# Two transformer blocks in one launch: projections' last weight blocks taken token tile by token tile, early residual loads, and gate columns with the weights stationary

## The chip, the cores and the metric

The kernel runs on one core of a Trainium2 chip. The metric is the time of one execution on the device, in microseconds (us). The core's engines each run their own program in order: TensorE (PE, matmuls, and the loading of its stationary operand, PEld), VectorE (DVE), ScalarE (ACT), GpSimd (POOL) and SyncE (SP). SP and POOL here mostly issue DMAs; an engine waits on semaphores that others count up.

## The reference, cut to what matters

Everything is float32, 1024 tokens by 1024 channels. A first block mixes dilated attention and a convolution; a second one mixes a gated delta rule and a pooling; each is followed by a feed-forward layer. What the change touches is how each of the four halves ends, and the gate columns of the second block:

```
# first block
x = x + rms_norm(merged @ w_mix_out, g_post_mix)
x = x + rms_norm(swiglu_ffn(h, w_ffn_in, w_ffn_out), g_post_ffn)      # last product: hidden @ w_ffn_out

# second block; p = h @ w_in, 1024 tokens and 256 tokens of context
qkv   = silu(depthwise_conv(p[..., Q_OFF:Z_OFF], conv_qkv))
gates = dn_gates(p[..., GATE_OFF:POOL_OFF], a_log, dt_bias)            # 16 columns: 4 heads x (beta, decay) x 2 directions
o     = rms_norm(bidirectional_delta(...), o_norm) * silu(z)
x = x + gt1 * rms_norm(concat(o, pool_out) @ w_out, g_post_mix)
x = x + gt2 * rms_norm(conv_glu_ffn(hx, w_up, conv_ffn, w_down), g_post_ffn)
```

## The kernel before, in words

A `Plan` writes a list of steps in Python; the five engine programs then walk this one list, and each engine runs the part of a step that is its own, in the list's order. Nothing is reordered later. Each float32 operand is split into a high and a low part, so a product of two 128-deep operands is three matmuls (high by high, low by high, high by low). Buffers go round in rings: a slot is reused once the tokens noted for it have come.

**Weights.** They come in blocks of 128 x 1024 (two 128-deep pieces of 512 columns). `fetch` is one step: SP loads the block into a `raw` slot (3), ACT copies its high part `whi` (L1976), DVE subtracts for `wlo` (L2197), both into a slot of a split ring (5). A fetch waits until the block that used the slot before has been read. `prefetch` keeps up to four blocks ahead; since a fetch is a step of its own, its ACT and DVE parts stand in these engines' order at the place where the plan called it. In the first block's mix and feed-forward, blocks of another kind (context modulation, taken unsplit) are interleaved with the projections' blocks and take raw slots alone.

**The eight ends.** A projection back to 1024 channels (`project_rows`) takes 512 tokens (a half, four tiles of 128) and makes 1024 columns in two column halves c = 0, 1, each in four PSUM banks, one for a token tile. For a block of weights there are 24 matmuls: 6 for each tile, tile 0 to 3. So with c = 1 all four banks fill together, and the last block completes them one after the other. Then `add_residual` goes through the four tiles. Of one tile: POOL loads the residual rows x (L1734) into one of two slots and later stores the sum (L1736); ACT squares both banks with a running sum (L2074) and takes a root (L2077); DVE adds the sums (L2356), scales (L2358), takes the reciprocal (L2360), and twice multiplies a bank by it and the gain (L2366) and adds it to x (L2369). POOL's queue is load 0, store 0, load 1, store 1 and so on. There are eight such ends, two halves each of `mix_out` (L898), `ffn_out` and `down` (the two feed-forwards) and `w_out`; they are called ends 1 to 8 below, in the order of time: 1 and 2 `mix_out`, 3 and 4 `ffn_out`, 5 and 6 `w_out`, 7 and 8 `down`. End 8 is the end of the program. During c = 0 `pump` gives other work (`streams`, for example the norm of the next tiles) a turn; before c = 1 `finish_background` takes all that is left of it.

**What follows an end.** After ends 1, 2, 3 and 7 PE goes on with the next projection of rows or of columns; after 4 a new stage begins, with norms of stored rows; after 5 and 6 the second feed-forward's norm reads the stored rows again and PE transposes them (L1793, waiting for DVE's L2215).

**The gate columns.** In `second_projections`, after the twelve 128-column groups of q, k, v (each with a short convolution on DVE of five taps, L2425 and L2431, and a silu on ACT), step `dn_gates` makes 16 columns for 1024 tokens and 256 of context: for each of 10 token tiles 8 pieces of depth, 3 matmuls each. The tokens are the stationary operand (128 x 128), the 16 weight columns go through. DVE copies the bank to `gate_in` (L2454); `dgate` computes sigmoid and softplus of it; then PE does the last z columns. The convolution of the last group and a part of the pooling stood behind the gates on DVE.

Of the kernel before, what the change touches and what calls it, by code (L numbers as in the profile page):

```python
# [152 lines left out]
class Plan:  # L153
# [206 lines left out]

    def project_rows(self, name, x, k_all, x_ready, steps=1):

        out = {}
        for c in range(2):
            if c == 1:
                self.finish_background()
            held = [self.take() for _ in range(4)]
            for k0 in range(0, k_all, 2):
                block = self.weights_take(name)
# [12 lines left out]
    def add_residual(self, banks, source, target, gain, work, row_ready):  # L382

        stored = []
        for t in range(4):
            (b0, y0), (b1, y1) = banks[(t, 0)], banks[(t, 1)]
            src, loaded = source(t)
            i, x, x_free = work["x"].next()
            j, stat, stat_free = work["stat"].next()
            st = self.add("residual", "resid", act=3, dve=7, src=src, x=x, x_free=latest(x_free, loaded), sem=f"in_r{i}",  # L390
                          landed=self.count(f"in_r{i}", 16), junk=work["junk"], junk_free=latest(stat_free, work["junk_free"]),
                          stat=stat, y=[(self.bank[b0], y0), (self.bank[b1], y1)], gain=gain, row_ready=latest(row_ready),
# [7 lines left out]
            stored.append(token)  # L400
        return stored

# [381 lines left out]
    def first_mix_outputs(self, free):  # L784
# [80 lines left out]
        for half in range(2):  # L865
# [33 lines left out]
            banks = self.project_rows("mix_out", chunks(merged, KD), KD, m_ready, steps=3)  # L899
            m_free = [banks[(3, 1)][1]]  # L900
            stored += self.add_residual(
                banks, lambda t, half=half: (a["x"][0, half * HALF + t * P:half * HALF + (t + 1) * P, :], ()),
                lambda t, half=half: s["x1"][half * HALF + t * P:half * HALF + (t + 1) * P, :], gain, work, gain_ready)
        return stored
# [3 lines left out]
    def feed_forward(self, free, source, target, gain, shift, gain_ready, post_ready, conv_gate, names, spare=(), then=None):  # L908
# [26 lines left out]
        for half in range(2):  # L935
# [47 lines left out]
            elif then:  # L983
                self.streams = [[then([two.full], stored)]]
            banks = self.project_rows(names[2], hidden, KF, a_ready)
            a_free = [banks[(3, 1)][1]]
            stored += self.add_residual(
                banks, lambda t, half=half: source(half * HALF + t * P, P),
                lambda t, half=half: target(half * HALF + t * P), post, work, post_ready)
        return stored  # L990

# [34 lines left out]
    def second_projections(self, free, x2):  # L1026
# [89 lines left out]

        block = self.weights_take("dn_gates")
        b, bank_free = self.take()
        groups = []
        for t in range(NT + CT):  # L1120
            src, tok = (x[t // 4] if t < NT else c), slice(t % 4 * P, (t % 4 + 1) * P)
            terms = []
            for k in range(KD):
                terms += [(src[0][:, k, tok], block.hi[:, k, :]), (src[1][:, k, tok], block.hi[:, k, :]),
                          (src[0][:, k, tok], block.lo[:, k, :])]
            groups.append((self.bank[b][:, 16 * t:16 * t + 16], terms))
        st = self.add("dn_gates", "dgate", dve=1, groups=groups, bank_free=bank_free, full=self.full(b), w_ready=block.ready,
                      ready=ready, free=free, dst=self.gate_in[:, :, :].rearrange("p t c -> p (t c)"),
                      src=self.bank[b][:, 0:16 * (NT + CT)])
        self.weights_done(block, st.full)  # L1130
        self.release(b, st.dve_done)
        self.delta_gates(st.dve_done, free)
        project_z(1)
# [393 lines left out]
    def second_mix_outputs(self, free, o_sb, x2):  # L1527
# [54 lines left out]
        for half in range(2):  # L1582
            banks = self.project_rows("w_out", chunks(mix[half], KD), KD, ready[half], steps=3)
            stored += self.add_residual(
                banks, lambda t, half=half: (s["x2"][half * HALF + t * P:half * HALF + (t + 1) * P, :], x2),
                lambda t, half=half: s["x3"][half * HALF + t * P:half * HALF + (t + 1) * P, :], gain, work, gain_ready)
            if half == 0:
# [94 lines left out]
def pool_program(pool, plan, sems):  # L1682
    w = Once(pool, sems)
    for st in plan.steps:
# [42 lines left out]
        elif kind == "row_load":  # L1727
            for token in st.free:
                w.wait_ge(*token)
            pool.dma_start(st.dst, st.src).then_inc(sems[st.sem], 16)  # L1730
        elif kind == "residual":
# [44 lines left out]
def tensor_program(pe, plan, sems):  # L1776
# [19 lines left out]
    for st in plan.steps:  # L1796
# [55 lines left out]
        elif kind == "rows":  # L1852
# [3 lines left out]
            for t in range(4):  # L1856
# [5 lines left out]
                for n, (a, b) in enumerate(terms):  # L1862
                    done = pe.matmul(st.banks[t][:, :], a, b, start=st.first and n == 0, stop=st.last and n == len(terms) - 1)  # L1863
                done.then_inc(sems[st.sems[t]], 1)
        elif kind == "row_gain":
            w.wait_ge(*st.spread_done)
# [8 lines left out]
        elif kind == "dn_gates":  # L1875
            w.wait_ge(*st.w_ready)
            for token in latest(st.ready, st.bank_free):
                w.wait_ge(*token)
            for y, terms in st.groups:
                done = product(y, terms)  # L1880
            done.then_inc(sems[st.full[0]], 1)
# [83 lines left out]
def scalar_program(act, plan, sems):  # L1965
    w = Once(act, sems)
    for st in plan.steps:
# [151 lines left out]
        elif kind == "pool_mix":  # L2119
            w.wait_ge(*st.full)  # L2120
            act.activation(st.dst, st.y, ACT.Copy, scale=st.scale).then_inc(sems["pool_act"], 1)
        elif kind == "dgate":
            done = sems["dgate_act"]
# [64 lines left out]
def vector_program(dve, plan, sems):  # L2188
    w = Once(dve, sems)
    for st in plan.steps:  # L2190
# [253 lines left out]
        elif kind == "box_diff":  # L2444
# [4 lines left out]
            dve.tensor_tensor(st.u, st.inv, st.u, ALU.subtract).then_inc(sems["pool_dve"], 1)  # L2449
        elif kind == "dn_gates":  # L2450
            w.wait_ge(*st.full)
# [186 lines left out]
def chunks(parts, n):  # L2638

    return [(parts[0][:, k, :], parts[1][:, k, :]) for k in range(n)]  # L2640
# [218 lines left out]
```

## Time and profile before

| | |
|---|---|
| time, median of 3 runs (lowest, highest) | 4400.2 us (4393.33, 4401.87) |
| time of the profiled execution | 4398.07 us |
| its span | 4396.3 us |
| PE busy | 3743.4 us, 85% |
| DVE, ACT, POOL busy | 46%, 28%, 7% |
| mean granted TensorE clock | 0.905 of full speed |

The span is what the trace covers; 1.8 us of the profiled execution's time lie around it. A row of a timeline has the start, the duration, the engine, the line of the kernel, the operation, what is written and what is read, and in brackets how long the engine was idle before it and what ended that. A granted clock of 1.00 is TensorE's upper level of 2.4 GHz, 0.50 the lower one of 1.2 GHz.

### The profile page before, as it was taken

The numbers are of one execution on the slowest core, as the hardware profiler recorded it, in microseconds if no ns is written. First come the engines' busy times: TensorE is split into PE (matmuls) and PEld (weight loads), VectorE is DVE, ScalarE is ACT, GpSimd is POOL, SyncE is SP. The second block draws the span as 40 slices with busy tenths as digits, with TensorE's granted clock in tenths as the row PEclk, the third lists the DMA queues.
The fourth block names the chain that finished last, engine by engine and source line by source line (L and its number), as shares of the span: only waits on it lengthen the run. The fifth ranks groups of instructions, "written<-read, shape, count | busy, mean of one in ns | idle before, by whom it ended". The sixth has DMA issues, their size and how long they took to land. (4 is left out here: it accounts for less than half of the span.)

```text
span 4396.3 us, 44360 instructions
## 1 busy us (share of the span) xinstructions
PE 3743.4 (85%) x17999; PEld 3086.7 (70%) x17999; DVE 2013.1 (46%) x3454; ACT 1215.2 (28%) x1861; POOL 304.2 (7%) x384
## 2 busy tenths in 40 slices
PE   7798998999398999999996898338786679999997
PEld 5676877877276778878875777337775568877875
DVE  5655254254454432433344563446555544445542
ACT  3133233233323322322223221212111222223321
POOL 1000001000000000000000000024341000000000
PEclk9899999899699999999997996668887889999998
DMA  3411112111253433433333211211112322233322
GB/s 111 85 58 54 51 51 63 45 54 49 78 199 119 161 128 129 144 106 130 106 114 124 66 63 54 74 45 32 27 38 66 117 94 86 77 115 125 96 92 72
DMA packets 148719, 384.67 MB, mean 87 GB/s; under 512 B 46894, under 2 KB 49699, under 8 KB 148516
## 3 DMA queue, kind: packets, MB, share of 16 engines
q1 hardware_dynamic: 125204, 305.07, 21.2%
q0 software_dynamic: 23312, 76.77, 5.8%
q8 instruction: 143, 2.34, 0.2%
q14 instruction: 60, 0.49, 0.0%
HBM read 325.07 MB, written 56.69 MB: 87 GB/s over the span
## 5 line engine op out<-in xcount | busy, mean ns | idle before, releaser
L2197 DVE TENSOR_TENSOR wlo<-raw,whi 128x1024 fp32r<-128x1024 f32 (+1 forms) x421 | 504.0, 1202 | 973.7 <-ACT whi L1976 971.8
L1782 PE MATMUL bank<-half_hi,whi 128*128 128x512 f32 x1664 | 667.7, 401 | 29.8 <-DVE wlo L2197 16.1
L1782 PE MATMUL bank<-half_hi,wlo 128*128 128x512 f32 x1664 | 663.1, 399 | 0.0
L1782 PE MATMUL bank<-half_lo,whi 128*128 128x512 f32 x1664 | 662.3, 398 | 0.0
L1976 ACT ACTIVATE whi<-raw 128x1024 fp32r<-128x1024 f32 (+1 forms) x421 | 433.4, 1035 | 550.0 <-PE bank L1863 289.9
L1782 PE MATMUL bank<-h_hi,whi 128*128 128x512 f32 x1024 | 415.6, 406 | 3.0 <-DVE h_lo L2323 1.6
L1782 PE MATMUL bank<-h_hi,wlo 128*128 128x512 f32 x1024 | 409.5, 400 | 0.0
L1782 PE MATMUL bank<-h_lo,whi 128*128 128x512 f32 x1024 | 408.2, 399 | 0.0
L1782 PEld LDWEIGHTS bank<-half_hi,whi 128*128 128x128 f32 x1664 | 317.3, 191 | 104.2 <-DVE wlo L2197 17.4
L1782 PEld LDWEIGHTS bank<-half_lo,whi 128*128 128x128 f32 x1664 | 317.3, 191 | 73.8 <-issue 0.5
L1782 PEld LDWEIGHTS bank<-half_hi,wlo 128*128 128x128 f32 x1664 | 316.4, 190 | 71.9
L2264 DVE SCALAR_TENSOR_TENSOR conv<-u,vec,conv 128x1024 f32<-128x1024 f32 x240 | 307.8, 1283 | 6.3
L1863 PE MATMUL bank<-whi,a_hi 128*128 128x512 f32 x704 | 283.0, 402 | 12.4 <-issue 12.4
L1863 PE MATMUL bank<-wlo,a_hi 128*128 128x512 f32 x704 | 280.3, 398 | 0.0
L1863 PE MATMUL bank<-whi,a_lo 128*128 128x512 f32 x704 | 280.1, 398 | 0.0
L1782 PEld LDWEIGHTS bank<-h_hi,whi 128*128 128x128 f32 x1024 | 197.9, 193 | 47.6 <-issue 3.2
L1782 PEld LDWEIGHTS bank<-h_hi,wlo 128*128 128x128 f32 x1024 | 196.7, 192 | 43.9
L1782 PEld LDWEIGHTS bank<-h_lo,whi 128*128 128x128 f32 x1024 | 197.6, 193 | 41.8
L1863 PEld LDWEIGHTS bank<-whi,a_hi 128*128 128x128 f32 x704 | 133.7, 190 | 44.1 <-issue 13.4
L1782 PE MATMUL bank<-v,turned 128*128 128x65 f32 x560 | 100.8, 331 | 65.5 <-ACT turned L2033 65.0
L1863 PEld LDWEIGHTS bank<-wlo,a_hi 128*128 128x128 f32 x704 | 133.5, 190 | 32.3
L1863 PEld LDWEIGHTS bank<-whi,a_lo 128*128 128x128 f32 x704 | 133.8, 190 | 30.7
(366 smaller groups left out, 5433.8 us busy)
## 6 DMA issues: line engine op xcount, KB each, us to landing
raw<-in_t_ffn_in_dram SPq DMA_DIRECT2D x88, 512.0 KB, 4.5
raw<-in_t_up_dram SPq DMA_DIRECT2D x88, 512.0 KB, 3.5
raw<-in_t_mod_dram SPq DMA_DIRECT2D x48, 512.0 KB, 3.5
raw<-in_t_ffn_out_dram SPq DMA_DIRECT2D x44, 512.0 KB, 3.5
raw<-in_t_down_dram SPq DMA_DIRECT2D x44, 512.0 KB, 3.5
raw<-in_t_glu_dram SPq DMA_DIRECT2D x32, 512.0 KB, 3.6
raw<-in_t_qk_dram SPq DMA_DIRECT2D x24, 512.0 KB, 3.5
scratch_x<-x POOLq DMA_DIRECT2D x24, 512.0 KB, 3.0
```

The source lines that it names most:

```text
L1782: done = pe.matmul(out, lhsT, rhs, start=n == 0, stop=n == len(terms) - 1)
L1863: done = pe.matmul(st.banks[t][:, :], a, b, start=st.first and n == 0, stop=st.last and n == len(terms) - 1)
L1976: act.activation(st.hi, st.raw, ACT.Copy).then_inc(sems["weight_act"], 1)
L2197: dve.tensor_tensor(st.lo, st.raw, st.hi.bitcast(F32), ALU.subtract).then_inc(sems["weight_dve"], 1)
L2264: dve.scalar_tensor_tensor(st.acc, src, weight, st.acc, ALU.mult, ALU.add).then_inc(done, 1)
```

## The change

Three things are edited, and nothing else.

With c = 1 the last two weight blocks (call them A and B) are taken together, in a step `rows_by_tile`: PE does tile 0's 6 matmuls of A and its 6 of B, then tile 1's, and so on. The bank of the last tile is counted twice, so that block A is known to be read after tile 3's 6 matmuls of it. Both blocks' slots are noted and `prefetch` is called after the step.

The residual's load becomes a step of its own, `resid_load`. Tiles 0 and 1 are loaded ahead of the column half c = 1, tiles 2 and 3 behind the residual steps of tiles 0 and 1.

The gate columns are made with the 16 weight columns stationary and 512, 512 and 256 tokens going through; ACT copies each result (16 rows) into a slot of the convolutions' ring, PE turns ten pieces of 16 x 128 back, and DVE copies as before. `pump` and `next_slot` are called there, which takes the last group's convolution ahead.

```
-    def project_rows(self, name, x, k_all, x_ready, steps=1):
+    def project_rows(self, name, x, k_all, x_ready, second, steps=1):
 ...
             if c == 1:
                 self.finish_background()
+                second()
             held = [self.take() for _ in range(4)]
             for k0 in range(0, k_all, 2):
+                if c == 1 and k0 == k_all - 4:
+                    blocks = [self.weights_take(name) for _ in range(2)]
+                    full = [self.full(b) for b, _ in held]
+                    block_read, full[3] = full[3], self.full(held[3][0])
+                    self.add("rows_by_tile", banks=[self.bank[b] for b, _ in held], sems=[f"bank{b}" for b, _ in held],
+ ...
+                    self.weights_done(blocks[0], block_read)
+                    self.weights_done(blocks[1], full[3])
+                    self.prefetch()
+                    break
 ...
+    def residual_load(self, t, source, work):
+        src, loaded = source(t)
+        i, x, x_free = work["x"].next()
+        work["x"].free[i] = None
+        self.add("resid_load", src=src, dst=x[:, :], free=latest(x_free, loaded), sem=f"in_r{i}")
+        return i, x, self.count(f"in_r{i}", 16)
+
+    def project_and_add(self, name, x, k_all, x_ready, source, target, gain, work, row_ready, steps=1):
+        loads, stored = [], []
+        banks = self.project_rows(name, x, k_all, x_ready,
+                                  lambda: loads.extend(self.residual_load(t, source, work) for t in range(2)), steps)
         for t in range(4):
 ...
+            if t < 2:
+                loads.append(self.residual_load(t + 2, source, work))
 ...
         block = self.weights_take("dn_gates")
+        i, (pad, _), pad_free = self.next_slot(ring)
+        flipped = pad[0:4 * DH, 0:S + CTX]
+        for src, sl, at in ((x[0], slice(0, HALF), 0), (x[1], slice(0, HALF), HALF), (c, slice(0, CTX), S)):
+            n = sl.stop - sl.start
+            b, bank_free = self.take()
+            st = self.add("dn_gates", "dgate", act=1, y=self.bank[b][0:4 * DH, 0:n], terms=self.column_terms(block, src, KD, sl),
+ ...
+            self.release(b, st.act_done)
+            self.pump(2)
 ...
+        st = self.add("dn_turn", "dgate", dve=1, flipped=st.act_done, bank_free=bank_free, full=self.full(b), free=free,
+                      turns=[(self.bank[b][:, 16 * t:16 * t + 16], flipped[:, t * P:(t + 1) * P]) for t in range(NT + CT)],
 ...
         elif kind == "residual":
-            for token in st.x_free:
-                w.wait_ge(*token)
-            pool.dma_start(st.x[:, :], st.src).then_inc(sems[st.sem], 16)
             w.wait_ge("resid_dve", st.dve + 7)
 ...
+        elif kind == "rows_by_tile":
+            for token in st.ready:
+                w.wait_ge(*token)
+            for t in range(4):
+                tok = slice(t * P, (t + 1) * P)
+                for token in st.bank_free[t]:
+                    w.wait_ge(*token)
+                for n, (hi, lo, ready) in enumerate(st.blocks):
+                    w.wait_ge(*ready)
+                    for k in range(2):
+                        x_hi, x_lo = st.x[2 * n + k]
+ ...
+                    if t == 3 and n == 0:
+                        done.then_inc(sems[st.sems[t]], 1)
+                done.then_inc(sems[st.sems[t]], 1)
```

On POOL, at the last end (`down`, tokens 512 to 1023), the queue of before: x_5_293 and x_5_294 are the two slots, `scratch_x` the rows as stored by the stage before.

```order
L1734 DMA x_5_294<-scratch_x 128x1024
L1736 DMA out_dram<-x_5_294 128x1024
L1734 DMA x_5_293<-scratch_x 128x1024
L1736 DMA out_dram<-x_5_293 128x1024
L1734 DMA x_5_294<-scratch_x 128x1024
L1736 DMA out_dram<-x_5_294 128x1024
L1734 DMA x_5_293<-scratch_x 128x1024
L1736 DMA out_dram<-x_5_293 128x1024
```

And the same eight of the changed kernel (L1759 is the load, L1762 the store):

```order
L1759 DMA x_5_294<-scratch_x 128x1024
L1759 DMA x_5_293<-scratch_x 128x1024
L1762 DMA out_dram<-x_5_294 128x1024
L1759 DMA x_5_294<-scratch_x 128x1024
L1762 DMA out_dram<-x_5_293 128x1024
L1759 DMA x_5_293<-scratch_x 128x1024
L1762 DMA out_dram<-x_5_294 128x1024
L1762 DMA out_dram<-x_5_293 128x1024
```

Two loads now stand ahead of the first store, and each later load stands behind the store of the tile that had its slot and ahead of the store of the next tile.

On DVE around the gate columns, before: the weights' split, two clears of the pooling's buffers, the copy to `gate_in` and the first step of the gates.

```order
L2197 TENSOR_TENSOR wlo_0_53<-raw_0_49,whi_0_52 128x1024
L2436 MEMSET pc_3_201 128x1280
L2436 MEMSET pr_3_205 128x2048
L2197 TENSOR_TENSOR wlo_0_55<-raw_0_50,whi_0_54 128x1024
L2454 COPY gate_in_67<-bank 128x160
L2462 TENSOR_TENSOR gate_in_67<-gate_in_67,dt_row_208 128x10x8
```

After (pad and acc are the last group's convolution, pc the pooling's columns):

```order
L2250 TENSOR_TENSOR wlo_0_55<-raw_0_50,whi_0_54 128x1024
L2478 TENSOR_SCALAR acc_3_198<-pad_3_197,vec_64 128x1284
L2484 SCALAR_TENSOR_TENSOR acc_3_198<-pad_3_197,vec_64,acc_3_198 128x1284 x2
L2493 COPY pc_3_201<-pu_203 128x16x64
L2496 TENSOR_TENSOR pc_3_202<-pc_3_201 128x16x78
L2484 SCALAR_TENSOR_TENSOR acc_3_198<-pad_3_197,vec_64,acc_3_198 128x1284 x2
L2496 TENSOR_TENSOR pc_3_201<-pc_3_202 128x16x76
L2496 TENSOR_TENSOR pc_3_202<-pc_3_201 128x16x72
L2507 COPY gate_in_67<-bank 128x160
L2515 TENSOR_TENSOR gate_in_67<-gate_in_67,dt_row_208 128x10x8
```

The last group's convolution and three of the pooling's additions, which stood behind the gates, now stand ahead of the copy.

On PE at the end of the gate columns, before (the second name is the stationary operand; z's first block follows):

```order
L1782 MATMUL bank<-whi_0_58,c_hi_191 128x16
L1782 MATMUL bank<-whi_0_58,c_lo_192 128x16
L1782 MATMUL bank<-wlo_0_59,c_hi_191 128x16
L1782 MATMUL bank<-whi_0_60,h_hi_189 128x512
L1782 MATMUL bank<-whi_0_60,h_lo_190 128x512
```

After:

```order
L1808 MATMUL bank<-c_hi_191,whi_0_58 16x256
L1808 MATMUL bank<-c_lo_192,whi_0_58 16x256
L1808 MATMUL bank<-c_hi_191,wlo_0_59 16x256
L1928 MATMUL bank<-ident_62,pad_3_195 128x16 x10
L1808 MATMUL bank<-whi_0_60,h_hi_189 128x512
```

The 240 matmuls of 16 columns have become 24 each of 512, 512 and 256, and ten turns that wait for ACT's copies stand ahead of z.

## Rows read from the trace of the kernel before

**Rows 1.** Page, part 1: busy time, share of the span, instructions.
```profile
PE 3743.4 (85%) x17999; PEld 3086.7 (70%) x17999; DVE 2013.1 (46%) x3454; ACT 1215.2 (28%) x1861; POOL 304.2 (7%) x384
```

**Rows 2.** Chain that ended last, at ends 7 and 8: start, us, what.
```profile
3990.21 5.64 DMA x<-scratch_x
...
4369.65 4.81 DMA x<-scratch_x
```

**Rows 3.** Timeline of DVE at end 8.
```profile
4365.88 0.76 DVE L2366 SCALAR_TENSOR_TENSOR bank<-bank,stat,post 128x512 f32<-128x512 f32 x1
...
4368.74 0.15 DVE L2356 TENSOR_TENSOR stat<-stat 128x1 f32<-128x1 f32 x1
...
4369.55 0.76 DVE L2366 SCALAR_TENSOR_TENSOR bank<-bank,stat,post 128x512 f32<-128x512 f32 x1
4374.48 0.69 DVE L2369 TENSOR_TENSOR x<-x,bank 128x512 f32<-128x512 f32 x1 [4.17 <-DMA x<-scratch_x]
```

**Rows 4.** Timeline of ACT at ends 7 and 8.
```profile
3983.38 1.06 ACT L1976 ACTIVATE whi<-raw 128x1024 fp32r<-128x1024 f32 x1 [4.54 <-PE bank L1863]
...
4363.45 0.60 ACT L2074 ACTIVATE junk<-bank 128x512 f32<-128x512 f32 x1 [22.11 <-PE bank L1863]
```

**Rows 5.** Timeline of POOL at end 8.
```profile
4369.12 0.54 POOL L1736 DMA_DIRECT2D out_dram<-x  x1 [354.50 <-DVE stat L2358]
...
4392.41 0.54 POOL L1736 DMA_DIRECT2D out_dram<-x  x1 [6.72 <-DVE x L2369]
```

**Rows 6.** DMA issues: count, KB each, median us from issue to landing.
```profile
scratch_x<-x POOLq DMA_DIRECT2D x24, 512.0 KB, 3.0
...
x<-scratch_x POOLq DMA_DIRECT2D x24, 512.0 KB, 4.8
```

**Rows 7.** Timeline of PE: first matmuls after a gap.
```profile
1361.65 0.79 PE L1863 MATMUL bank<-whi,m_hi 128*128 128x512 f32 x1 [3.42 <-DVE wlo L2197]
...
1398.95 0.80 PE L1782 MATMUL bank<-oT_hi,whi 128*128 128x512 f32 x1 [7.28 <-DVE wlo L2197]
...
1547.47 0.80 PE L1782 MATMUL bank<-half_hi,whi 128*128 128x512 f32 x1 [6.50 <-DVE wlo L2197]
...
1968.29 0.80 PE L1782 MATMUL bank<-half_hi,whi 128*128 128x512 f32 x1 [6.30 <-DVE wlo L2197]
...
2379.70 1.97 PE L1793 MATMUL bank<-ident,x 128*128 128x128 f32 x8 [16.70 <-DVE x L2215]
...
3488.23 1.97 PE L1793 MATMUL bank<-ident,x 128*128 128x128 f32 x8 [10.31 <-DVE x L2215]
...
3572.47 1.01 PE L1793 MATMUL bank<-ident,x 2*128 2x2 f32 x8 [14.82 <-DVE x L2215]
...
4014.46 0.80 PE L1782 MATMUL bank<-half_hi,whi 128*128 128x512 f32 x1 [3.30 <-DVE wlo L2197]
```

**Rows 8.** Stretches: length, busy us (count) of PE, PEld, DVE, ACT, POOL, granted clock.
```profile
2672.00:2719.00 47.00, 47.00 (x223) 47.00 (x223) 1.03 (x1) 0.00 (x0) 0.00 (x0) 0.50 0.00 0
3940.00:3989.00 49.00, 49.00 (x212) 39.48 (x211) 13.52 (x16) 11.00 (x17) 0.00 (x0) 1.00 0.32 97
4015.00:4030.00 15.00, 15.00 (x55) 11.92 (x54) 9.81 (x15) 6.49 (x9) 0.00 (x0) 0.81 0.52 176
```

**Rows 9.** Timeline of DVE around the gate columns.
```profile
2719.15 0.32 DVE L2454 COPY gate_in<-bank 128x160 f32<-128x160 f32 x1 [46.12 <-PE bank L1782]
...
2732.75 0.88 DVE L2425 TENSOR_SCALAR acc<-pad,vec 128x1284 f32<-128x1284 f32 x1
...
2741.88 4.07 DVE L2443 TENSOR_TENSOR pc<-pc 128x1216 f32<-128x1216 f32 x3
```

**Rows 10.** Timeline of PE: the first gate matmul, z's first, the last convolution's turns.
```profile
2670.03 0.18 PE L1782 MATMUL bank<-whi,half_hi 128*128 128x16 f32 x1
...
2731.75 0.80 PE L1782 MATMUL bank<-whi,h_hi 128*128 128x512 f32 x1 [12.63 <-DVE wlo L2197]
...
2747.35 1.07 PE L1793 MATMUL bank<-ident,acc 128*128 128x128 f32 x4 [1.85 <-ACT acc L2108]
```

More of the change, by code:

```diff
@@ L380, in project_rows @@
         return out
-    def add_residual(self, banks, source, target, gain, work, row_ready):
-        stored = []
+    def residual_load(self, t, source, work):
[8 more added lines that the diff above has]
+                                  lambda: loads.extend(self.residual_load(t, source, work) for t in range(2)), steps)
         for t in range(4):
             (b0, y0), (b1, y1) = banks[(t, 0)], banks[(t, 1)]
-            src, loaded = source(t)
-            i, x, x_free = work["x"].next()
+            i, x, landed = loads[t]
             j, stat, stat_free = work["stat"].next()
-            st = self.add("residual", "resid", act=3, dve=7, src=src, x=x, x_free=latest(x_free, loaded), sem=f"in_r{i}",
-                          landed=self.count(f"in_r{i}", 16), junk=work["junk"], junk_free=latest(stat_free, work["junk_free"]),
+            st = self.add("residual", "resid", act=3, dve=7, x=x, landed=landed, junk=work["junk"],
+                          junk_free=latest(stat_free, work["junk_free"]),
                           stat=stat, y=[(self.bank[b0], y0), (self.bank[b1], y1)], gain=gain, row_ready=latest(row_ready),
@@ L898, in first_mix_outputs @@
                     self.v_g_pre_ffn, None, work, [one.full], self.vec_ready, self.next_ready)]]
[L899 to L903, printed above, removed]
+            more, last = self.project_and_add(
+                "mix_out", chunks(merged, KD), KD, m_ready, lambda t, half=half: (a["x"][0, half * HALF + t * P:half * HALF + (t + 1) * P, :], ()),
+                lambda t, half=half: s["x1"][half * HALF + t * P:half * HALF + (t + 1) * P, :], gain, work, gain_ready, steps=3)
+            m_free = [last]
+            stored += more
         return stored
@@ L984, in feed_forward @@
                 self.streams = [[then([two.full], stored)]]
[L985 to L988, printed above, removed]
+            more, last = self.project_and_add(
+                names[2], hidden, KF, a_ready, lambda t, half=half: source(half * HALF + t * P, P),
                 lambda t, half=half: target(half * HALF + t * P), post, work, post_ready)
+            a_free = [last]
+            stored += more
         return stored
@@ L1117, in second_projections @@
         block = self.weights_take("dn_gates")
-        b, bank_free = self.take()
[L1119 to L1130, printed above, removed]
+        i, (pad, _), pad_free = self.next_slot(ring)
[4 more added lines that the diff above has]
+            st = self.add("dn_gates", "dgate", act=1, y=self.bank[b][0:4 * DH, 0:n], terms=self.column_terms(block, src, KD, sl),
+                          ready=latest(block.ready, ready), bank_free=bank_free, full=self.full(b), dst=flipped[:, at:at + n],
+                          free=latest(pad_free))
+            self.release(b, st.act_done)
+            self.pump(2)
+        self.weights_done(block, st.full)
+        b, bank_free = self.take()
+        st = self.add("dn_turn", "dgate", dve=1, flipped=st.act_done, bank_free=bank_free, full=self.full(b), free=free,
+                      turns=[(self.bank[b][:, 16 * t:16 * t + 16], flipped[:, t * P:(t + 1) * P]) for t in range(NT + CT)],
+                      dst=self.gate_in[:, :, :].rearrange("p t c -> p (t c)"), src=self.bank[b][:, 0:16 * (NT + CT)])
         self.release(b, st.dve_done)
+        ring.free[i] = [st.full]
         self.delta_gates(st.dve_done, free)
@@ L1582, in second_mix_outputs @@
         for half in range(2):
[L1583 to L1586, printed above, removed]
+            more, _ = self.project_and_add(
+                "w_out", chunks(mix[half], KD), KD, ready[half], lambda t, half=half: (s["x2"][half * HALF + t * P:half * HALF + (t + 1) * P, :], x2),
+                lambda t, half=half: s["x3"][half * HALF + t * P:half * HALF + (t + 1) * P, :], gain, work, gain_ready, steps=3)
+            stored += more
             if half == 0:
@@ L1730, in pool_program @@
             pool.dma_start(st.dst, st.src).then_inc(sems[st.sem], 16)
+        elif kind == "resid_load":
+            for token in st.free:
+                w.wait_ge(*token)
+            pool.dma_start(st.dst, st.src).then_inc(sems[st.sem], 16)
         elif kind == "residual":
-            for token in st.x_free:
-                w.wait_ge(*token)
-            pool.dma_start(st.x[:, :], st.src).then_inc(sems[st.sem], 16)
             w.wait_ge("resid_dve", st.dve + 7)
@@ L1875, in tensor_program @@
         elif kind == "dn_gates":
-            w.wait_ge(*st.w_ready)
             for token in latest(st.ready, st.bank_free):
                 w.wait_ge(*token)
-            for y, terms in st.groups:
-                done = product(y, terms)
+            product(st.y, st.terms).then_inc(sems[st.full[0]], 1)
+        elif kind == "dn_turn":
+            w.wait_ge(*st.flipped)
+            for token in st.bank_free:
+                w.wait_ge(*token)
+            for y, piece in st.turns:
+                done = pe.transpose(y, piece, ident[0:4 * DH, 0:4 * DH])
             done.then_inc(sems[st.full[0]], 1)
@@ L2121, in scalar_program @@
             act.activation(st.dst, st.y, ACT.Copy, scale=st.scale).then_inc(sems["pool_act"], 1)
+        elif kind == "dn_gates":
+            w.wait_ge(*st.full)
+            for token in st.free:
+                w.wait_ge(*token)
+            act.activation(st.dst, st.y, ACT.Copy).then_inc(sems["dgate_act"], 1)
         elif kind == "dgate":
```

11 lines of the change are left out of this document (9 added, 2 removed).

## Prediction, made before the changed kernel ran

> **What bounds the kernel now.** I read the page's busy times first. PE is at work for 85% of the span [rows 1], so PE bounds the kernel wherever it runs at its upper clock without a gap, and the change can only win where PE waits, runs slowly or does work that is not needed. The chain of waits came next. At ends 7 and 8 it leaves PE and goes over loads of x, one for each tile from the second on; one of each end stands in [rows 2]. So I read the gaps on PE: after ends 1, 2, 3 and 7 it waits 7.28, 6.50, 6.30 and 3.30 us for a `wlo` from DVE, and after ends 4, 5 and 6 it waits 16.70, 10.31 and 14.82 us for a norm that starts from stored rows [rows 7]. A table of stretches shows the clock: 47 us around the gate columns at 0.50, a stretch inside a projection at 1.00, and one behind the gap of 3.30 us at 0.81 [rows 8].
>
> **One matmul.** 212 matmuls in 49 us at clock 1.00 are 0.231 us each for 512 columns [rows 8]; 6 are 1.39, 18 are 4.2, 24 are 5.5. After the gap of 3.30 us, 55 take 15 us, or 2.3 us more than 55 x 0.231 = 12.7 [rows 8]: what a spell at the lower clock costs.
>
> **The residual's tail (loads moved, tiles finished in turn).** At end 8 tile 0's store goes at 4369.12 and tile 3's at 4392.41 [rows 5], so three tiles take 23.3 us, 7.8 each. A tile without a wait needs 0.81 (4368.74 to 4369.55) and 2.86 (4365.88 to 4368.74), so 3.67; the rest is a wait for x of 4.17 us [rows 3]. The reason is POOL's queue: store 0 at 4369.12 [rows 5] and the next tile's load behind it, at 4369.65 [rows 2]. A load takes 4.8 us to land, a store 3.0 [rows 6].
>
> After, with tile 0's end as zero: tile 1's x has been there for long, so it ends at 3.7. Store 0 goes at 0.3 and has landed at 3.3; load 2 is issued at 3.4, its x is there at 8.2, and tile 2 has then two additions and one multiplication left (0.6 + 0.8 + 0.7): 10.3. Store 1 goes at 4.0, landed at 7.0, load 3 lands at 11.9, tile 3 ends at 14.0. So 14.0 instead of 23.3: **9.3 us less**. The lower bound is three tiles of DVE alone, 11.0 (12.3 us less); the upper one is that load 2 gains nothing and only tile 1's wait of 4.17 goes. I take 9.3, since it is made of the landing times.
>
> Besides, tile 0's bank is full 36 matmuls before PE's end instead of 18: 4.2 us sooner. At end 8 ACT's first square, at 4363.45, is released by PE alone [rows 4]; where nothing else holds ACT back, the tail ends 13.5 us sooner.
>
> **What that costs: ACT's queue.** The fetch into block A's slot stands ahead of the residual on ACT. At end 7 its `whi` starts at 3983.38, released by PE [rows 4]: by the order of steps that is the end of block A, 24 matmuls before PE's end. After the change A is read 6 matmuls before the end, 4.2 us later; the squares behind it come 4.2 us later instead of 4.2 sooner. I find this in ends 4, 5, 6 and 7. At ends 1 to 3 a modulation block, unsplit, lies in the sequence, so that the split takes the slot of the block before A; at end 8 there is no fetch left. So tails shorten by 13.5 at ends 1, 2, 3, 8 and by 9.3 - 4.2 = 5.1 at ends 4 to 7.
>
> **The ends, one by one.**
> - Ends 1 to 3: the `wlo` that PE waits for stands behind tile 3's steps on DVE. At ends 2 and 3 it comes 13.5 us sooner, more than the gaps of 6.50 and 6.30. At end 1 block B's weight is late itself (the gap of 3.42 at 1361.65), so PE stops 18 matmuls earlier and tile 0 is full no sooner; 9.3 us still cover the 7.28 [rows 7]. The gaps go, and with each a spell at the lower clock of about 2.3: 7.3 + 6.5 + 6.3 + 6.9 = **27.0**. What is late next is the bank, which DVE frees in tile 0; bound from below: the gaps alone, 20.1.
> - Ends 4 to 6: the norm starts from the last stored tile, with 16.70, 10.31 and 14.82 us of gap to take it from: 3 x 5.1 = **15.3**. A new wait for a bank at PE's end lies inside these gaps.
> - End 7: here PE went on at once at its end (3.30 of gap came later, for `wlo`). Now the first bank comes free about 1.4 us before PE's end plus `whi`'s 1.07 and a tile of 3.67, so some 3.3 us after it. The new wait takes the place of the old: **0**, with 3.3 either way as bounds.
> - End 8: the last store goes at 4392.41 [rows 5] and the span ends 3.9 us later; all of it moves: **13.5**.
>
> The gap of 3.30 us was followed by a granted clock of 0.81 [rows 7, 8]. The Trainium skill ("TensorE: Matmul & The Clock Gate", section "HAM oscillation — how this bites in real kernels") has it that idle spells between bursts of matmuls put the array back to the lower clock; the trace agrees at that place. By that rule a new wait at end 7 keeps its spell of 2.3 us, as the sum has it; were the wait too short for it, the sum would be 2.3 lower.
>
> **The gate columns.** Before, the first of the 240 starts at 2670.03 [rows 10], and DVE's copy waits for PE until 2719.15 [rows 9]: 49.1 us. 223 of them lie in 47 us at clock 0.50, 0.21 us each [rows 8]. After: 48 matmuls over 512 columns at 0.231 and 24 over 256 at about half of it, 11.1 + 2.8 = 13.9. No row has a stationary operand of 16 columns. From above I bound it by the lower clock, 27.8; from below by half of 13.9, if a narrow operand were cheaper. I take 13.9, the row of the same 512 columns. Behind it come ACT's copy, 0.6 like a square of the same size [rows 4], and ten turns, 1.07 us for four [rows 10], so up to 2.7. The copy to `gate_in` would start at 2670.0 + 13.9 + 0.9 + 2.7 = 2687.5. DVE has the convolution ahead of it now: 2732.75 to 2745.95 in before [rows 9], 13 us that lay behind the gates (one addition of the pooling in it stays there), and it starts after the split, around 2673 (2719.15 less its wait of 46.12), so it ends at 2685 and lies under PE. Gain 2719.15 - 2687.5 = 31.7. The chain from there to z is the same 12.6 us [rows 10]. Of the z columns, the gap of 1.85 at 2747.35 goes, since the convolution is done [rows 10]; **33.5** in all. If the convolution weren't hidden, 12 us would come back.
>
> **Sum.** 27.0 + 15.3 + 0 + 13.5 + 33.5 = 89.3. From the profiled execution (span 4396.3, time 4398.1) that is 4308.8. The median shown, 4400.2, is 2.1 above it, inside the spread of the three runs, and I add nothing: **4309 us**.
>
> **Rivals.**
> 1. *The inner tails are worth nothing.* What follows ends 1 to 6 waits for something else as long (weights just landing, norm loads), as the gap of 3.42 inside a projection [rows 7] suggests; against it, the gaps of 6 to 7 us come behind the residual's last step on DVE. Only end 8 and the gates remain: 4398.1 - 13.5 - 33.5 = 4351.
> 2. *The narrow operand runs at the lower clock*, as the matmuls in its place do now [rows 8]. The gates then take 27.8 instead of 13.9: 4309 + 14 = 4323. For it: clock 0.50 throughout that stretch. Against: 512 columns go through, as in the stretches at 1.00.
> 3. *Slower: the weight stream.* `rows_by_tile` wants B's `wlo` 18 matmuls sooner and frees A's slot 18 later. If the splits set PE's pace at the ends, each of seven ends loses 4.2 us in tile 0, 3.3 at the bank and 2.3 of clock, 9.8 in all or 68.6, and the shorter tails gain nothing since PE waits for weights. Against 47 from end 8 and the gates this gives 4420; it decides above 47 / 7 = 6.7 us an end. For it: four of the gaps name `wlo`. Against: only one of eight ends shows B late, and a fetch is four blocks ahead.
> 4. *It does nothing that shows*: the early loads wait for their slots until the old time and the gates' chain is paid back in z: 4398.
>
> **How the numbers follow.** The forecast has 0.60, with a range of its own from 4292 (tails at DVE's bound, a cheaper narrow operand) to 4322. Rival 1 has 0.15, rival 2 0.14, rival 3 0.06, rival 4 0.05. From 4288 to 4352 lie the forecast, rival 2 and most of rival 1. Within 0.2% (8.8 us) a measurement of this kernel can't tell from no change; rival 4 fills that with 0.03, the rest of it lies just faster. Faster 0.91, same 0.03, slower 0.06.
>
> **What would show it.** Tails: at end 8 three tiles in about 14 us instead of 23.3, tile 1 without a wait for x. Ends 1 to 3: no gap behind a `wlo` of 6 us or more. Ends 4 to 7: `whi` ahead of the residual, 6 matmuls before PE's end. Gates: 72 matmuls in about 14 us at clock 1.00, the copy to `gate_in` some 32 us sooner relative to the last pooled columns. It is wrong if the new gaps at the bank sum to more than 15 us, if the gates' stretch keeps clock 0.50, or if the gaps of 6 to 7 us stay with another name as releaser.

## The result and the profile after

The changed kernel takes 4323.2 us in the median of four runs (4316.9 to 4326.6) against 4396.8 before: a ratio of 0.983, 95% interval 0.9813 to 0.9847, or 74 us less. The forecast was 4309 and 89 us less; the time lies in the stated range. The profiled execution is the fastest of the four, 4316.9 with a span of 4315.1, 81.2 under the span before. The account below is made of the two profiled ones, whose difference is 7.6 us larger than that of the medians.

The first view is PE's timeline of the changed kernel, the first matmuls after a gap, to be held against [rows 7].

```profile
1357.70 0.80 PE L1903 MATMUL bank<-whi,m_hi 128*128 128x512 f32 x1 [7.51 <-DVE wlo L2250]
...
1390.23 0.80 PE L1808 MATMUL bank<-oT_hi,whi 128*128 128x512 f32 x1 [4.15 <-DVE wlo L2250]
...
2191.56 0.47 PE L1889 MATMUL bank<-whi,a_hi 128*128 128x512 f32 x1 [2.27 <-issue]
...
2321.98 0.76 PE L1808 MATMUL bank<-whi,half_hi 128*128 128x512 f32 x1 [3.46 <-DVE x L2422]
...
2350.18 1.97 PE L1819 MATMUL bank<-ident,x 128*128 128x128 f32 x8 [8.73 <-DVE x L2268]
...
3401.98 0.76 PE L1889 MATMUL bank<-whi,mix_hi 128*128 128x512 f32 x1 [8.56 <-DVE stat L2409]
...
3419.62 1.97 PE L1819 MATMUL bank<-ident,x 128*128 128x128 f32 x8 [10.00 <-DVE x L2268]
...
3480.02 0.47 PE L1808 MATMUL bank<-half_hi,whi 128*128 128x512 f32 x1 [3.50 <-DVE x L2422]
...
3500.94 1.01 PE L1819 MATMUL bank<-ident,x 2*128 2x2 f32 x8 [7.99 <-DVE x L2268]
...
3507.74 0.37 PE L1808 MATMUL bank<-beside,whi 128*128 128x4 f32 x1 [5.79 <-DVE beside L2280]
...
3923.80 0.47 PE L1808 MATMUL bank<-half_hi,whi 128*128 128x512 f32 x1 [3.46 <-DVE x L2422]
```

The gaps behind ends 2 and 3 are gone (between 1500 and 2190 PE has no wait for a `wlo` of 1.5 us or more), that of end 1 is 4.15 instead of 7.28. New are the waits of 3.46 to 3.50 us for a bank (DVE's L2422 frees it) at the ends 4, 6 and 7. The wait of 8.56 us at end 5 is not new: before, it was 8.43. Two matmuls of before for this and for the table:

```profile
2217.32 0.47 PE L1863 MATMUL bank<-whi,a_hi 128*128 128x512 f32 x1 [2.27 <-issue]
...
3470.26 0.76 PE L1863 MATMUL bank<-whi,mix_hi 128*128 128x512 f32 x1 [8.43 <-DVE stat L2356]
```

The gap before end 6's norm went from 14.82 to 7.99, but 3.50 us of that stand at 3480.02 now and 2.7 more at 3507.74, where before waited 3.14.

The same matmul in both traces gives where the time went, stretch by stretch:

| from, to | before | after | shift so far | of the stretch | forecast |
|---|---|---|---|---|---|
| start, to block B's first matmul at end 1 | 1361.65 | 1357.70 | -4.0 | -4.0 | 0 |
| end 1, to the next projection's first matmul | 1499.93 | 1491.90 | -8.0 | **-4.1** | **-9.6** |
| ends 2 and 3 | 2217.32 | 2191.56 | -25.8 | -17.7 | -17.4 |
| end 4 | 2379.70 | 2350.18 | -29.5 | -3.8 | -5.1 |
| q, k, v columns | 2639.55 | 2612.30 | -27.3 | +2.3 | 0 |
| gates and z | 2773.89 | 2707.04 | -66.9 | -39.6 | -33.5 |
| delta rule | 3470.26 | 3401.98 | -68.3 | -1.4 | 0 |
| ends 5 and 6 | 3576.62 | 3507.74 | -68.9 | **-0.6** | **-10.2** |
| end 7 | 4242.74 | 4173.11 | -69.6 | -0.7 | 0 |
| end 8 | 4396.3 | 4315.1 | -81.2 | -11.6 | -13.5 |

The 4.0 us of the first row lie ahead of everything that the change shortens, and kernels that are alike up to there differ by more: `gates_only` of the experiments, which is the kernel before up to the gate columns, reaches that matmul at 1367.97, 6.3 us later than before. So they are not a gain of the change, and end 1 gave 4.1 us, not 8.0.

POOL's timeline of the changed kernel at end 8, against [rows 5]; L1762 is a store, L1759 a load:

```profile
4295.40 0.54 POOL L1762 DMA_DIRECT2D out_dram<-x  x1 [350.30 <-DVE stat L2411]
4298.59 0.53 POOL L1759 DMA_DIRECT2D x<-scratch_x  x1 [2.65 <-DMA out_dram<-x]
4299.11 0.54 POOL L1762 DMA_DIRECT2D out_dram<-x  x1
4304.62 0.53 POOL L1759 DMA_DIRECT2D x<-scratch_x  x1 [4.97 <-DMA out_dram<-x]
...
4311.25 0.54 POOL L1762 DMA_DIRECT2D out_dram<-x  x1 [5.26 <-DVE x L2422]
```

Three tiles take 4311.25 - 4295.40 = 15.9 us instead of 23.3, not 14.0. Store 0 lands in 3.2 (3.0 was forecast), and load 2 is issued at once. Store 1 is issued 0.5 us behind load 2 and has landed only at 4304.62, after 5.5 us; load 3 waits for that. The page's part 6 says the same of all ends, to be held against [rows 6]: stores 4.7 instead of 3.0.

```profile
scratch_x<-x POOLq DMA_DIRECT2D x24, 512.0 KB, 4.7
...
x<-scratch_x POOLq DMA_DIRECT2D x24, 512.0 KB, 4.4
```

The chain at ends 5 and 6 of the changed kernel shows what became of their gain:

```profile
3414.34 3.92 DMA scratch_x<-x
...
3485.28 5.33 DMA scratch_x<-x
...
3497.81 7.00 DMA scratch_x<-x
3504.89 1.60 POOLq L1714
```

The last store of end 5, into whose slot the norm loads next, lands in 3.92 us; the last one of end 6, for which a stage's start waits, in 7.00. In the chain of before they took 2.89 and 3.59:

```profile
3485.81 2.89 DMA scratch_x<-x
...
3570.11 3.59 DMA scratch_x<-x
```

ACT of the changed kernel at end 5: the fetch's `whi`, held by PE for 8.46 us, and the first square directly behind it, as the prediction had it (against [rows 4]).

```profile
3392.16 1.06 ACT L2024 ACTIVATE whi<-raw 128x1024 fp32r<-128x1024 f32 x1 [8.46 <-PE bank L1905]
3393.13 0.58 ACT L2122 ACTIVATE junk<-bank 128x512 f32<-128x512 f32 x1
```

For the gate columns a stretch of the changed kernel (columns as in [rows 8]; the first gate matmul starts at 2642.69), DVE's copy (against [rows 9]) and z's first matmul (against [rows 10]):

```profile
2642.00:2657.00 15.00, 14.73 (x76) 7.20 (x74) 12.36 (x10) 2.95 (x5) 0.00 (x0) 1.00 0.01 2
```
```profile
2658.02 0.33 DVE L2507 COPY gate_in<-bank 128x160 f32<-128x160 f32 x1 [0.46 <-PE bank L1928]
```
```profile
2670.36 0.80 PE L1808 MATMUL bank<-whi,h_hi 128*128 128x512 f32 x1 [12.38 <-DVE wlo L2250]
```

The clock stays at 1.00, and from the first gate matmul to the copy it is 15.3 us instead of 49.1. From the copy to z's first matmul it is 12.3 us, before 12.6.

### The profile page after: what moved, and what is told of

It is laid out like the page before. It is cut to its first block and busy times, and to the rows that moved or that the text cites. A ratio compares the mean times of both kernels' runs of the same rounds, so it can differ in the third digit from the quotient of the medians.

```text
span 4315.1 us, 44048 instructions
## 1 busy us (share of the span) xinstructions
PE 3694.5 (86%) x17841; PEld 3033.6 (70%) x17841; DVE 2014.4 (47%) x3454; ACT 1218.4 (28%) x1864; POOL 304.9 (7%) x384
## 5 line engine op out<-in xcount | busy, mean ns | idle before, releaser
L1889 PE MATMUL bank<-whi,a_hi 128*128 128x512 f32 x640 | 256.8, 401 | 12.5 <-issue 12.5
L1889 PE MATMUL bank<-wlo,a_hi 128*128 128x512 f32 x640 | 254.2, 397 | 0.0
L1889 PE MATMUL bank<-whi,a_lo 128*128 128x512 f32 x640 | 254.2, 397 | 0.0
L1889 PEld LDWEIGHTS bank<-whi,a_hi 128*128 128x128 f32 x640 | 121.1, 189 | 41.2 <-issue 13.4
L1808 PEld LDWEIGHTS bank<-v,turned 128*128 128x128 f32 x560 | 93.7, 247 | 78.5 <-ACT turned L2081 77.7
L1889 PEld LDWEIGHTS bank<-wlo,a_hi 128*128 128x128 f32 x640 | 121.1, 189 | 29.4
```

## The experiments

The question was where the expected 10 us of ends 5 and 6 went. The theory: taking the blocks by tile holds ACT's split, and by that the residual, back at ends 4 to 7, and stores next to loads land late. The rival: whatever follows the inner ends waits for something else. All medians are of four runs; before (seven runs in each of the three groups) was 4399.7, 4396.3 and 4397.3.

**The parts alone.** `gates_only` is before with the gate columns of the change, `tails_only` the changed kernel with those of before.

```
 gates_only:  - project_rows / add_residual of the change   + those of before
 tails_only:  - dn_gates, dn_turn of the change             + dn_gates of before
```

> The kernel before with the gate columns of the change alone (16 weight columns stationary, ACT copies, turns, convolution ahead). In the trace of the changed kernel the stretch from the first gate matmul to the next stage moved 39 to 40 us against the ends around it. Theory A (parts add up): 4397 - 39 = 4358, within 4353 to 4363. Theory B (the gates' gain is partly given back later, since the stages behind wait for DMAs anyway): under 25 us, above 4372.

> The changed kernel with the gate columns of before: both edits of the ends alone. Theory A (parts add up): the ends give 74 - 39 = 35 by the medians or 42 by the profiled runs, so 4355 to 4362. Theory B (inner ends are worth nothing, only the last one): 13, so 4384.

Measured: 4361.9 (ratio 0.9912, 0.9897 to 0.9927) and 4362.9 (0.9916, 0.9901 to 0.993). The product, 0.983, is the whole change. Both gains are real and independent; the ends give 37 us, far more than the last one's 12. The rival falls as far as all inner ends are meant.

**The two edits of the ends apart.**

```
 loads_only:  -                if c == 1 and k0 == k_all - 4:
              +                if False:
 rows_only:   -            i, x, landed = loads[t]
              +            i, x, landed = self.residual_load(t, source, work)
              ... (and the two places that loaded ahead are taken out)
```

> The changed kernel with the last two weight blocks taken block by block as before; early loads and gates stay. Theory A (taking the blocks by tile holds block A until 6 matmuls before the end, so ACT's split in front of the residual comes 4.2 us late at ends 4 to 7, and at ends 1 to 3 its 4.2 us are not needed): by tile costs 4.2 at each of ends 4, 5, 6, some 3 at end 7, and gives 4.2 at end 8 and some 2 at end 1, so this kernel is 5 to 12 us faster than the changed one, 4311 to 4318. Theory B (taking by tile shortens every tail): it is 4.2 x 5 to 8 = 20 to 34 us slower, 4343 to 4357.

> The changed kernel with each tile's load again directly ahead of its store in POOL's queue (load 0, store 0, load 1, ...); taking by tile and gates stay. Theory A: the tails are 23 us again; ends 1 to 3 keep 4.2 each at most, end 8 gains 4.2, ends 4 to 6 lose 4.2 each and end 7 some 5: the ends sum to about 0, so the gates alone, 4355 to 4365. Theory B (both edits give something at each end): 4397 - 39 - 8 x 4.2 = 4324.

Measured: 4312.4 (0.9804, 0.9789 to 0.9818) and 4368.2 (0.9931, 0.9914 to 0.9947). So the early loads are worth 50 us beside the gates (4361.9 - 4312.4), and taking the blocks by tile costs: 11 by the medians on top of the early loads (the intervals overlap from 0.9813 to 0.9818), 6 on top of the gates alone (overlap from 0.9914 to 0.9927). The gaps of `loads_only` on PE say where:

```profile
1362.17 0.76 PE L1889 MATMUL bank<-whi,m_hi 128*128 128x512 f32 x1 [3.45 <-DVE wlo L2250]
...
2354.01 1.97 PE L1819 MATMUL bank<-ident,x 128*128 128x128 f32 x8 [10.09 <-DVE x L2268]
...
3402.06 0.76 PE L1889 MATMUL bank<-whi,mix_hi 128*128 128x512 f32 x1 [4.48 <-DVE stat L2409]
...
3505.08 0.38 PE L1808 MATMUL bank<-beside,whi 128*128 128x4 f32 x1 [5.77 <-DVE beside L2280]
```

This run reached block B of end 1 4.5 us later than the changed kernel did (1362.17 and 1357.70), so the two are counted from there. Against the changed kernel it is 4.3 us faster over end 1, 8.0 slower over ends 2 and 3, 4.4 faster over end 4, then 6.5 faster up to the matmul at 3505.08, 5.3 faster over end 7 and 2.9 slower at end 8. So taking by tile gives something at ends 2, 3 and 8 and costs at ends 1 and 4 to 7. At end 5 PE waits 4.48 us instead of 8.56, and there is no wait at the bank at ends 4, 6 and 7. In `rows_only`, with the old loads behind the late split, these waits are longest:

```profile
1401.29 0.80 PE L1806 MATMUL bank<-oT_hi,whi 128*128 128x512 f32 x1 [11.15 <-DVE wlo L2248]
...
3437.23 0.77 PE L1887 MATMUL bank<-whi,mix_hi 128*128 128x512 f32 x1 [12.47 <-DVE stat L2407]
```

**The split moved.** If ACT's split is what taking by tile costs, moving it and nothing else must give the cost back.

```
                     self.weights_done(blocks[1], full[3])
-                    self.prefetch()
 ...
             stored.append(token)
+            if t == 1:
+                self.prefetch()
```

> The changed kernel with one move: the fetch into block A's slot stands behind the residual of tile 1 instead of ahead of tile 0's. Theory A (at ends 4 to 7 ACT's split ahead of the squares is what taking by tile costs): the residual there starts 8 us before PE's end; end 7 loses its gap of 3.5 and a spell of the lower clock, ends 4 to 6 start their norms 5 to 8 us sooner: 18 to 28 us less than the changed kernel, 4295 to 4305, and faster than the one with the blocks in the old order (4312). Theory B (the cost lies in PE's own order or in the weights that come later): 4320 or more, since this makes the next weights later still.

Measured: 4284.4 (0.9752, 0.9736 to 0.9768), 39 us less than the changed kernel and 28 less than `loads_only` (34 and 23 by the ratios). The theory holds, and the gain is larger than its own range. ACT at end 5 of this kernel: the roots of tiles 0 and 1 (L2126) now stand ahead of the split.

```profile
3376.99 0.20 ACT L2126 ACTIVATE stat<-stat 128x1 f32<-128x1 f32 x1 [0.42 <-DVE stat L2412]
...
3380.66 0.20 ACT L2126 ACTIVATE stat<-stat 128x1 f32<-128x1 f32 x1 [1.36 <-DVE stat L2412]
...
3382.75 1.06 ACT L2025 ACTIVATE whi<-raw 128x1024 fp32r<-128x1024 f32 x1 [1.88 <-PE bank L1906]
```

PE's gaps of 3.5 us at the ends 4, 6 and 7 and that of 8.56 at end 5 are all gone, and so are the 4.15 us behind end 1. By the same matmuls in both traces, counted from block B at end 1 (1362.24 here), end 1 gains 8.2 us, ends 2 and 3 lose 1.6, and ends 4 to 7 gain 8.6, 9.2, 9.9 and 4.3; other stages together lose 2.0. So one place came on top of the four that I had named, end 1. ACT there, in the kernel before, in the changed one and in this one:

```profile
1367.58 1.06 ACT L1976 ACTIVATE whi<-raw 128x1024 fp32r<-128x1024 f32 x1 [5.77 <-DMA raw<-in_t_conv_out_dram]
```
```profile
1364.53 1.06 ACT L2024 ACTIVATE whi<-raw 128x1024 fp32r<-128x1024 f32 x1 [6.67 <-DMA raw<-in_t_conv_out_dram]
1365.50 0.58 ACT L2122 ACTIVATE junk<-bank 128x512 f32<-128x512 f32 x1
```
```profile
1362.30 0.57 ACT L2123 ACTIVATE junk<-bank 128x512 f32<-128x512 f32 x1
...
1370.99 1.05 ACT L2025 ACTIVATE whi<-raw 128x1024 fp32r<-128x1024 f32 x1
```

In the changed kernel, as before, a split stands ahead of the residual at end 1 too, and waits there for its weights' load: the first square comes 7.8 us behind block B's first matmul (1357.70). With the fetch moved it comes 0.1 us behind it, and the split follows tile 1's root. The move takes the fetch's load on SP and its subtraction on DVE along; that ACT's place in the queue is what counts is read from these rows and was not tested apart from them.

**Stores and loads in POOL's queue.** `stores_first` puts load 2 behind store 1:

```
-            if t < 2:
-                loads.append(self.residual_load(t + 2, source, work))
+            if t == 1:
+                loads.extend(self.residual_load(n, source, work) for n in (2, 3))
```

> The changed kernel with POOL's queue load 0, load 1, store 0, store 1, load 2, load 3, store 2, store 3: load 2 now behind store 1 instead of 0.5 us ahead of it. Theory A (a store issued right behind a load on this queue lands late, 5.5 us instead of 2.9, and load 3 waits for it): store 1 lands in 3 to 3.5, load 3 is issued some 2 us sooner, three tiles take 14 to 15 us instead of 15.9; up to 1.5 us at each of seven ends, 4313 to 4322. Theory B (both share the bytes' time, whichever is first): load 2 lands 1.2 to 3 us later, nothing gained, 4323 to 4335.

Measured: 4317.7 (0.9824, 0.981 to 0.9839), inside the first theory's range and not told apart from the changed kernel by its interval. The mechanism is read from POOL at end 8:

```profile
4298.32 0.54 POOL L1762 DMA_DIRECT2D out_dram<-x  x1 [351.16 <-DVE stat L2411]
4301.99 0.54 POOL L1762 DMA_DIRECT2D out_dram<-x  x1 [3.13 <-DVE stat L2411]
4302.51 0.53 POOL L1759 DMA_DIRECT2D x<-scratch_x  x1
4305.25 0.53 POOL L1759 DMA_DIRECT2D x<-scratch_x  x1 [2.20 <-DMA out_dram<-x]
...
4313.33 0.54 POOL L1762 DMA_DIRECT2D out_dram<-x  x1 [3.13 <-DVE x L2422]
```

Store 1 lands in 3.3 us when the load is behind it, 5.5 when the load is 0.5 us ahead. Three tiles take 15.0 us instead of 15.9.

**A third slot.** The second block gets a third x slot (the first keeps two), so that at ends 5 to 8 tiles 0 to 2 are loaded ahead and only tile 3 waits for a store. The norms of that block load into the same ring, so they get the slot too. `loads_slots3` does this with the blocks in the old order, `slots3_split` with the blocks by tile and the split moved.

```
-        self.work = work = self.row_work(free)
+        self.work = work = self.row_work(free, 3)
 ...
-                                  lambda: loads.extend(... for t in range(2)), steps)
+                                  lambda: loads.extend(... for t in range(len(work["x"].free))), steps)
-            if t < 2:
-                loads.append(self.residual_load(t + 2, source, work))
+            if len(loads) < 4:
+                loads.append(self.residual_load(len(loads), source, work))
```

> Blocks in the old order, early loads, gates of the change (4312 in the run before), and at ends 5 to 8 three x slots instead of two: tiles 0, 1, 2 loaded ahead, tile 3 behind store 0. Theory A (the tail is set by loads that wait for stores): three tiles of DVE alone, 11.0 us instead of 15.9, and the last store lands alone: 5 us at end 8, 4 to 6 at ends 5 and 6, nothing at end 7: 4296 to 4302. Theory B (the time of the stores' landing and the norms set ends 5 and 6): only end 8, 4307.

> The changed kernel with both: three x slots at ends 5 to 8, and the fetch into block A's slot behind tile 1's residual. Theory A, both gains: 4323 - 22 - 15 = 4286, within 4278 to 4294, the fastest of all. Theory B (each hides the other's gain, since PE waits for the bank or the norm's loads): about the better of the two alone, 4296 to 4305.

Measured: 4292.3 (0.9765, 0.975 to 0.978), 20 less than `loads_only`, and 4265.5 (0.9706, 0.9691 to 0.972), 58 less than the changed kernel and the fastest of all. Both lie below the first theory's range. POOL at end 8 of `slots3_split`:

```profile
4248.32 0.54 POOL L1763 DMA_DIRECT2D out_dram<-x  x1 [356.95 <-DVE stat L2412]
4251.51 0.53 POOL L1760 DMA_DIRECT2D x<-scratch_x  x1 [2.65 <-DMA out_dram<-x]
...
4259.32 0.53 POOL L1763 DMA_DIRECT2D out_dram<-x  x1 [3.13 <-DVE x L2423]
```

Three tiles take 11.0 us, the lower bound of the prediction: DVE alone. On top of that, `best2` puts the remaining loads behind store 1 at all ends:

```
             if t == 1:
+                loads.extend(self.residual_load(n, source, work) for n in range(len(loads), 4))
                 self.prefetch()
-            if len(loads) < 4:
-                loads.append(self.residual_load(len(loads), source, work))
```

> The fastest so far (three x slots at ends 5 to 8, the fetch into block A's slot behind tile 1's residual; 4265) with the remaining loads behind store 1 at every end, so that no store is issued right behind a load. Theory A (late landing of store 1 still costs): 0.8 us at each of ends 1 to 4, and the norm after ends 5 and 6 begins a little sooner: 4258 to 4264. Theory B (with the tails this short nothing waits for it any more): 4263 to 4268.

Measured: 4268.5 (0.9706, 0.9691 to 0.972), not told apart from `slots3_split`: the order of these DMAs gives nothing more that these runs would show.

**The convolution ahead of the gates.** `gates_nopump` is the changed kernel without the three turns for other work:

```
             self.release(b, st.act_done)
-            self.pump(2)
```

> The changed kernel without the three turns given to other work in the gate columns: the last group's convolution stands behind the gates on DVE again. Theory A (the convolution ahead lies under PE and shortens what follows): the copy to gate_in comes at the same time, but z's stretch gets its gap behind the silu back and the stage's last stores come later: 4 to 7 us slower than the changed kernel, 4327 to 4330. Theory B (in z's stretch the convolution is hidden anyway): 4323, within 3.

Measured: 4331.0 (4324.6 to 4335.9; ratio 0.9851, 0.9835 to 0.9867), 8 slower by the medians, a little outside the theory's range; the interval overlaps that of the changed kernel from 0.9835 to 0.9847. On DVE the convolution starts behind z's weights, and the gap that z had before is back on PE:

```profile
2671.91 0.88 DVE L2477 TENSOR_SCALAR acc<-pad,vec 128x1284 f32<-128x1284 f32 x1
```
```profile
2686.42 0.66 PE L1818 MATMUL bank<-ident,acc 128*128 128x128 f32 x4 [1.85 <-ACT acc L2155]
```

The copy to `gate_in` comes at 2658.61, as in the changed kernel (2658.02), but from there to the next stage's first matmul (2711.32 here) it is 52.7 us instead of 49.0. So 3.7 us of the difference are the convolution's. Of the rest 3.0 lie in the delta rule behind it, up to the first matmul of `o_sum` (600.3 instead of 597.3 us). No edit touches that stage, and it took 597.2 to 601.5 us in the twelve traces, so it is not shown that these 3.0 come from the convolution.

## Why the prediction was right or wrong

- **The tail (9.3 us):** the mechanism was right, tile 1 no longer waits, but the size was off: 23.3 - 15.9 = 7.4. The step that failed is "Store 1 goes at 4.0, landed at 7.0": it took the median landing time of the stores before [rows 6], which stood 0.5 us ahead of a load and not behind one (4369.12 and 4369.65 [rows 2, 5]). Behind a load it is 5.5 us, and `stores_first` showed 3.3 with the order turned.
- **Tile 0 sooner by 4.2 at end 8:** right. Store 0 moved from 4369.12 to 4295.40, 73.7, of which 69.6 had been gained before: 4.1. With the tail that makes 11.6 for the end instead of 13.5.
- **ACT's queue:** right in kind at ends 4 to 7, and the most costly point of the change: 39 us by `split_late`, end 1 included. I had priced it at 4.2 an end as a loss of gain, without seeing that the change was better without it, and at nothing for end 1, where a split that waits for its load (6.67 us) stands ahead of the squares.
- **Ends 5 and 6 (5.1 each):** wrong, 0.6 for both. Tile 0's store goes 4.1 and 5.1 us later, as ACT's queue had it (3398.46 and 3481.56, before 3462.79 and 3546.96; counted from PE's end at end 5 and from the half's first matmul at end 6). From store 0 to store 3 it is 7.1 and 6.9 us less, not 9.3. And the last store lands later, in 3.92 instead of 2.89 us and in 7.00 instead of 3.59; the prediction let the landing stay as it was. So end 5 gave 7.1 - 4.1 - 1.0 = 2.0 us, and end 6 lost 5.1 + 3.4 - 6.9 = 1.6. Why the last store of end 6 took 7.00 is not shown: three weight loads were issued beside it from 3497.03 on, but no run takes them away.
- **End 7 (0):** right, -0.7. The bank came 3.46 us after PE's end, 3.3 was forecast. The stretch behind that gap has a granted clock of 0.89 and 59 matmuls in 15 us, 1.4 us more than at 0.231 each; the sum had 2.3. The Trainium skill's rule that idle spells between bursts of matmuls put the array back to the lower clock ("TensorE: Matmul & The Clock Gate", section "HAM oscillation — how this bites in real kernels") agrees with this trace.

```profile
3924.00:3939.00 15.00, 15.00 (x59) 12.00 (x59) 8.61 (x21) 5.64 (x14) 2.67 (x5) 0.89 0.53 175
```

- **Ends 2 and 3:** right, 17.7 in place of 17.4. **End 4:** 3.8 in place of 5.1.
- **End 1 (9.6):** wrong, 4.1. Block B was late as forecast, and PE's wait moved forward (7.51 at 1357.70). But 4.15 of the 7.28 us behind it stayed: the step "9.3 us still cover the 7.28" failed. The three tiles took 18.1 us there (before 23.8), 5.7 less and not 9.3, and tile 0's store went 0.9 later behind block B, since the load that ACT's split waits for came that much later (a wait of 6.67 us, before 5.77). Stores 0 and 3:

```profile
1371.73 0.54 POOL L1762 DMA_DIRECT2D scratch_x<-x  x1 [239.03 <-DVE stat L2411]
...
1389.87 0.54 POOL L1762 DMA_DIRECT2D scratch_x<-x  x1 [7.23 <-DVE x L2422]
```

- **The gates (33.5):** 39.6. The narrow operand ran at clock 1.00, so rival 2 is out; the copy came at the forecast distance less 2 (15.3 against 17.5). The term that was too small is z's stretch: I counted 1.85 for the convolution moved ahead, and from the copy to the next stage it gave 54.7 - 49.0 = 5.7.
- **The sum:** that the time came near the forecast is in part luck. Shortfalls of 9.6 us at ends 5 and 6, 5.5 at end 1, 1.9 at end 8 and 3.6 elsewhere stand against 6.1 that the gates gave beyond their term, 4.0 that arose ahead of end 1 in this pair of traces, and 2.4 elsewhere. By the medians it is 74 us of 89.
- **Rivals:** rival 1 (4351) was right about ends 5 and 6 and half right about end 1, but not about ends 2 to 4. Rivals 3 and 4 did not happen: no new wait for `wlo` came at an end but the first.

Open: the late landing at end 6, and 2.3 us between 2380 and 2640. PE resumes there both times after a gap of 8.9 us and then runs some 8 matmuls before and 12 after at 0.43 us each instead of 0.23, which explains 0.9. In the first two thirds of the stretch behind it the granted clock is 0.95 and 0.95, before 0.98 and 0.97, and PE's busy time in all of it is 1.8 us longer; `split_late` has 0.98 and 0.97 again. So it is time at the lower clock; what brought it on is not shown.

## What to carry to other kernels

When work is issued in program order, look at what a longer-held buffer puts ahead of the critical steps: a refill that waits for the buffer belongs behind the steps that the path needs, and moving one such call was worth half as much as the whole change. Price a DMA by what is in flight beside it, not by its median alone. Two slots make a load wait for a store's landing; the third slot brought the tail at end 8 down to the engine's own time. And count a shift between two traces from a matmul ahead of the first edit: here 4 us had come before it.

## What the runs showed of the hardware

A 512 KB store issued 0.5 us behind a load of the same size on POOL's queue landed in 5.5 us, the same store 0.5 us ahead of the load in 3.3. A matmul with a stationary operand of 16 columns and 512 columns going through took 0.23 us, as one with 128 stationary columns, at a granted clock of 1.00; the 16-column moving form had run at 0.50. After the wait of 3.46 us at end 7 the first matmuls came 0.23 to 0.31 us apart and only then eight starts 0.42 to 0.43 apart.
